# A hybrid RWKV-7 and gated-linear-attention step: the decay low-rank product as one rounded product over stacked parts, and the Gram relay issued from two engines

## The chip, the cores and the metric

The kernel runs on the 8 cores of one Trainium2 chip, one program per core with its own inputs. The metric is the device time in microseconds of the slowest core of one execution. Engines are named as in the profile: PE is TensorE, PEld its weight load, DVE VectorE, ACT ScalarE, POOL GpSimd, SP SyncE.

## The reference, cut to what matters

One decoder layer runs over a prompt of 1024 tokens and over 8 single new tokens (one for each core). Two mixers work on the same normalised input `xn`, are gated and summed, and a SwiGLU feed-forward layer follows. Two places matter here.

```python
# GLA: the forget gate of each head comes from a product of rank 16
g_lo  = xn @ w_in[:, gl0:gl0 + 16]                      # 16 columns
log_a = log_sigmoid(g_lo @ gla_a2 + gla_ab) / 16        # 4 heads x 128 keys
S = diag(exp(sum log_a)) S + k^T v                      # chunked over the tokens

# RWKV-7: per head, token by token
S_t = S_{t-1} (diag(w_t) - kk_t^T (a_t * kk_t)) + v_t^T k_t
o_t = S_t r_t
```

The kernel computes the RWKV-7 recurrence in chunks of 64 tokens, and each chunk needs the inverse of a unit triangular 64 x 64 matrix made of the products of its keys (the Gram matrix).

## The kernel before, in words

Every core holds all tokens up to its own 128 (padded in front), plus its sample token. Arrays lie with channels on the partitions and 1026 tokens along the free axis, cut into three pieces of 342 (`XB`; `TB` is the same with 341 at the end). The kernel has four stages: norm and the first low-rank projections (to about 54 us), four GLA heads (to about 266 us), eight pairs of RWKV-7 heads (to about 940 us), output projection and feed-forward layer.

**Split products.** The large projections are done with operands rounded to the type `F32R`: a weight tile and an input tile each become a high part (a rounding copy) and a low part (the remainder), and a product is three products, high x high, high x low and low x high (`split_mm`, line 612). All other products have plain `F32` operands; the trace shows each of them as two records. Rounding the weights is done by ACT (`weight_high`, line 1128 on), the remainder by DVE (line 1445) or POOL (`pair_low`, L547).

**The decay product.** `GLO` holds the 16 low-rank inputs of all tokens, copied from PSUM by ACT (L1180). `GA2` holds the 16 x 128 weights of one head in its first 16 partitions; POOL clears the other rows once (line 552) and SP loads each head's weights (L437, and line 452 for head 0), after the decay product of the head before is done. `decay(h)` (line 664) is three F32 products of 128 x 128 by 342 columns; head 0 does it behind the second tile of values, the others in `meanwhile` (line 696) at the end of the head before. ACT then takes the three banks (`decay_exponents`, line 1188), DVE makes running sums (`decay_sums`, line 1507), ACT two exponentials of 1024 columns (`decays`), and only then goes on to empty the banks of values that PE is filling.

**The order of the work** is written out by hand: each engine has its own program, and semaphores join them. PE interleaves the chunk steps of pair i with the projections of pair i + 1 (`PRODUCTS`, `COST` and `SLOT` place them), and fills the second phase of a pair (`chunk_products`, line 861) with projection pieces at fixed places (`KEYS_FIRST`, `KEYS_AT`, `KEYS_AFTER`).

**The Gram relay.** PE makes the Gram matrices of all 16 chunks and 2 heads, DVE masks them into `GL` in two halves by chunk (L1704, semaphore `gram_ready`). The diagonal 16 x 16 blocks have to be spread over the partitions, one block on each, and for that they go through DRAM. SP does it in `relay(i)` (line 458), in this order:

- wait for both halves of `GL`; store it in two DMAs of 64 partitions each (L463); wait until both have landed;
- load the 16 x 16 blocks, one to a partition (L466); DVE inverts them in 18 small steps (`block_inverses`, line 1664, first step L1669);
- store the inverses (L471); wait; load them back in two DMAs (L478, semaphore `relay_c`);
- DVE expands them to `X_` (L1743, semaphore `x_dense`), POOL to `Y` (L586). PE waits for `x_dense` (line 988) before the first level of the block inversion. What PE has to do before that wait is fixed by the lists above.

```python
                if i:                     # SP, line 496, for pair i
                    relay(before)         # the relay of pair i - 1
                    sp.wait_ge(done[2], JOB[2, ("G", before)])
                pair_part(i, "G", W_G, W_LORA)      # 512 KB of gate weights, L432
```

**ACT in the second phase of a pair** (`second_phase`, line 1339): the last piece of the V mix, values by tokens (`VTT`, half 0), queries by tokens (`AT`, half 0 and half 1, line 1356), `VTT` half 1, then keys by tokens, each behind a PE transpose.

Of the kernel before, what the change touches and what calls it, by code (L numbers as in the profile page):

```python
# [171 lines left out]
def hybrid_step(nc, xT, xo, gains, consts, w_lo, w_glo, mu_lo, w_gla, w_gla2, glapar, w_pair, par,  # L172
                gla_s, wkv_s, w_o, w_gu, w_d, yT, shT, wkvp, glap, wkvs, glas):
    with ExitStack() as ctx:
# [35 lines left out]
        WVH, WVL = rounded("wv_high", ws_at + 2048, 2 * D), rounded("wv_low", ws_at + 4096, 2 * D)  # L210
        WGH, WGL = rounded("wglo_high", END - 2 * D, D), rounded("wglo_low", END - D, D)
# [66 lines left out]
        GLO = at(take(XC), XC)  # L278
# [65 lines left out]
        entry_low, glo_done, glo_ready = sem("entry_weights_low_ready"), sem("glo_done"), sem("glo_ready")  # L344
        pair_lo = sem("pair_weights_low_ready")
# [5 lines left out]
        gs_loaded, g_clear = sem("gla_state_loaded"), sem("gla_low_rank_rows_cleared")  # L351
# [57 lines left out]

        block = ctx.enter_context(nc.Block())  # L410

        @block.sync
        def _(sp):
# [20 lines left out]
            for h in range(GH):  # L434
                if h:
                    sp.wait_ge(done[2], JOB[2, ("g decay", h - 1)])
                    sp.dma_start(GA2[0:16, :], w_gla2[h, :, :]).then_inc(gw_loaded["A2"], 16)  # L437
# [12 lines left out]
                if h == 0:  # L450
                    sp.wait_ge(g_clear, 1)
                    sp.dma_start(GA2[0:16, :], w_gla2[0, :, :]).then_inc(gw_loaded["A2"], 16)
# [5 lines left out]
            def relay(i, meanwhile=None):  # L458

                sp.wait_ge(gram_ready, i * 2 + 2)  # L460
                for e in range(2):
                    half = gram_dram[e * BLK * PITCH // 2:(e + 1) * BLK * PITCH // 2]
                    sp.dma_start(half.rearrange("(c x) -> c x", x=4 * PITCH)[:, 0:CR * CR]  # L463
                                 .rearrange("c (p t) -> p c t", t=CR), GL[64 * e:64 * e + 64, :, :]).then_inc(relay_g, 16)
# [16 lines left out]
            for i in range(NP):  # L481
# [14 lines left out]
                if i:  # L496
                    relay(before)
                    sp.wait_ge(done[2], JOB[2, ("G", before)])
                pair_part(i, "G", W_G, W_LORA)
# [41 lines left out]
        def _(pool):  # L541
# [9 lines left out]
            pool.wait_ge(entry_low, 2)  # L551
            nc.gpsimd.memset(GA2, 0.0).then_inc(g_clear, 1)
            pool.wait_ge(xn_ready, KT)
            pool.dma_start(shT[:, :, :], XR[:, :, T - 1:TS]).then_inc(shift_stored, 16)
            nc.gpsimd.tensor_copy(XO, XR[:, :, O0 - 1:XC]).then_inc(own_ready, 1)
            for h in range(GH):
                if h == GH - 1:
                    pair_low(0, "V")
                pool.wait_ge(g_sp, h * (NG + 1) + 1)
                if h:  # L560
                    pool.wait_ge(g_stored, 32 * h)
                pool.dma_start(GS0, gla_s[h, :, :]).then_inc(gs_loaded, 16)
                pool.wait_ge(g_sp, h * (NG + 1) + NG + 1)
                pool.dma_start(glap[h, :, :], SP[0]).then_inc(g_stored, 16)
                pool.wait_ge(g_s1, h + 1)
                pool.dma_start(glas[h, :, :], GS0).then_inc(g_stored, 16)
# [41 lines left out]
        def _(pe):  # L608
# [55 lines left out]
            def decay(h):  # L664
                if h == 0:
                    pe.wait_ge(glo_ready, 3)
                pe.wait_ge(gw_loaded["A2"], h * 16 + 16)
                for b, (c0, n) in enumerate(TB):
                    pe.wait_ge(out_of[b], JOB[b, ("g decay", h)] - 1)
                    mm(bank[b][:, 0:n], GA2, GLO[:, c0:c0 + n], True, True).then_inc(done[b], 1)  # L670
# [448 lines left out]
        def _(act):  # L1119
# [14 lines left out]

            def gla_high_values(h):
# [42 lines left out]
            for b, (c0, n) in enumerate(XB):  # L1178
                act.wait_ge(glo_done, b + 1)
                nc.scalar.copy(GLO[:, c0:c0 + n], bank[5 + b][:, 0:n]).then_inc(glo_ready, 1)  # L1180
            for b in FULL:
# [36 lines left out]
            for h in range(GH):  # L1218
# [17 lines left out]
                if h + 1 < GH:  # L1236
                    gla_high_keys(h + 1)
                else:
# [100 lines left out]
            def second_phase(i):  # L1339
# [14 lines left out]
                for hf in range(2):  # L1354
                    act.wait_ge(at_done, i * 2 + hf + 1)
                    by_tokens(AT, hf, bank[QUERIES_BANK[hf]], 1.0).then_inc(at_ready, 1)
                act.wait_ge(done[1], JOB[1, ("VT", i)])
# [69 lines left out]
        def _(dve):  # L1427
# [65 lines left out]
            for b in FULL:  # L1493
                shift(LO, b, "lo", N_T0, MULO[:, 1:2], b + 1)
            gla_low_keys(0)
# [435 lines left out]
```

## Time and profile before

| | us |
|---|---|
| Median of 3 runs | 1096.01 (1094.33 to 1097.32) |
| The profiled execution, its own time | 1092.72 |
| Its span on the slowest core (core 0), first to last instruction | 1090.9 |
| Spans of the 8 cores | 1068.0 to 1090.9 |
| PE busy, core 0 | 1001.1 (92%) |
| DVE / ACT / POOL busy, core 0 | 469.2 / 321.2 / 139.8 |
| Granted TensorE clock, mean, core 0 to core 7 | 0.93, 0.93, 0.92, 0.93, 0.95, 0.94, 0.95, 0.94 |

A granted clock of 1 is 2.4 GHz and of 0.5 is 1.2 GHz. A busy matmul engine is not the whole story: the row of the page that matters is the chain of work that ended last, which is followed back from the last instruction, at each step to what released it. "Issue" in it is time in which the engine waited for nothing that the profile names. A releaser is inferred, so where an engine resumes within a tenth of a microsecond of an instruction that it is coded to wait for, that instruction is taken as what released it. Idle time of an engine matters only where PE waits for what comes out of it. Core 0 is meant unless another core is named.

### The profile page before, as it was taken

How to read it: one execution, taken by the hardware profiler on the slowest of the kernel's cores; microseconds unless marked ns; L12 is line 12 of the kernel's file. 1: busy time of each engine (PE TensorE's matmuls, PEld its weight loads, DVE VectorE, ACT ScalarE, POOL GpSimd, SP SyncE). 2: the span in 40 equal slices, each digit the busy share in tenths (PEclk: the TensorE clock that was granted, in tenths of full speed). 3: DMA queues.
4: the chain of work that ended last, by engine and by line, in shares of the span. 5: the costliest groups of instructions: out<-in, count | busy, mean ns of one | idle time of the engine just before them, and what ended most of it. 6: DMA issues, size and time to landing. Idle time of an engine off the chain costs nothing.

```text
span 1090.9 us, 27233 instructions; the slowest of 8 cores (1068.0 to 1090.9 us)
## 1 busy us (share of the span) xinstructions
PE 1001.1 (92%) x12400; PEld 887.5 (81%) x12400; DVE 469.2 (43%) x1045; ACT 321.2 (29%) x552; POOL 139.8 (13%) x83
## 2 busy tenths in 40 slices
PE   5999999998898998899899999889999977789996
PEld 3988989898798698598589688688688777689996
DVE  1824343523363563654654555554454543310001
ACT  5442333322540431431441431431331320110010
POOL 0000000000121311311311311311320310000000
PEclk9899999999798899999899899899799898599998
DMA  9311222211111111121121130130232077079752
GB/s 263 116 59 49 83 68 64 69 44 57 60 26 41 61 37 32 61 37 32 61 37 32 62 66 3 61 65 3 62 84 80 5 163 229 11 239 304 249 183 50
DMA packets 74516, 90.23 MB, mean 83 GB/s; under 512 B 54160, under 2 KB 57440, under 8 KB 72224
## 3 DMA queue, kind: packets, MB, share of 16 engines
q1 hardware_dynamic: 73456, 86.37, 27.3%
q0 software_dynamic: 944, 2.11, 0.6%
q8 instruction: 98, 1.61, 0.6%
q14 instruction: 18, 0.15, 0.0%
HBM read 80.06 MB, written 8.40 MB: 81 GB/s over the span
## 4 chain that ended last, share of the span: by engine, by line
PE 80%; DVE 9%; issue 5%; DMA 3%; ACT 3%; SPq 0%; DVEq 0%; ACTq 0%
PE bank L610 78%; ACT phase L1126 1%; DMA gram_relay<-phase 1%; DVE phase L1617 1%; DMA phase<-gram_relay 1%; PE bank L920 1%; DVE phase L1612 1%; DVE phase L1487 1%; DMA phase<-in_xT 1%; ACT L1122 1%; PE bank L896 0%; DVE phase L1779 0%; DVE phase L1628 0%; PE bank L884 0%; DVE phase L1677 0%
## 5 line engine op out<-in xcount | busy, mean ns | idle before, releaser
L610 PEld LDWEIGHTS bank<-phase 64*64 64x64 f32 (+2 forms) x4504 | 175.7, 140 | 84.0 <-issue 44.0
L610 PE MATMUL bank<-phase 64*64 64x64 f32 (+3 forms) x4504 | 217.9, 233 | 22.2 <-DVE phase L1628 12.4
L610 PE MATMUL bank<-phase,kept 64*64 64x64 f32 (+2 forms) x2368 | 209.6, 263 | 11.3 <-ACT phase L1126 8.3
L610 PEld LDWEIGHTS bank<-phase,kept 64*64 64x64 f32 (+1 forms) x2368 | 179.2, 167 | 27.1 <-issue 12.1
L610 PE MATMUL bank<-x_parts,wk_high 128*128 128x342 f32 x624 | 155.6, 333 | 11.2 <-issue 6.7
L610 PE MATMUL bank<-kept 128*128 128x129 f32 (+3 forms) x752 | 142.2, 328 | 10.4 <-DVE phase L1487 3.2
L610 PEld LDWEIGHTS bank<-kept 128*128 128x128 f32 (+1 forms) x752 | 104.8, 203 | 27.0 <-issue 6.1
L610 PEld LDWEIGHTS bank<-x_parts,wk_high 128*128 128x128 f32 x624 | 107.1, 192 | 15.9 <-issue 7.2
L1126 ACT ACTIVATE phase<-bank,kept 128x342 f32<-128x342 f32 (+2 forms) x120 | 62.2, 535 | 185.6 <-PE bank L610 185.0
L610 PE MATMUL bank<-kept,phase 64*64 64x64 f32 (+2 forms) x2072 | 94.0, 234 | 23.1 <-issue 22.7
L610 PEld LDWEIGHTS bank<-kept,phase 64*64 64x64 f32 (+2 forms) x2072 | 87.1, 148 | 27.1 <-issue 25.5
L610 PE MATMUL bank<-x_parts,wv_high 128*128 128x342 f32 x384 | 106.8, 363 | 0.0
L610 PE MATMUL bank<-wv_high,x_parts 128*128 128x256 f32 (+1 forms) x544 | 100.2, 284 | 1.7 <-ACT phase L1207 1.7
L610 PE MATMUL bank<-x_parts,wk_low 128*128 128x342 f32 x312 | 101.0, 324 | 0.0
L1126 ACT ACTIVATE phase<-phase 128x1025 f32<-128x1025 f32 (+4 forms) x93 | 76.3, 834 | 67.2 <-DVE phase L1823 37.7
L1126 ACT ACTIVATE phase<-bank 128x512 f32<-128x512 f32 (+1 forms) x102 | 45.3, 478 | 143.6 <-PE bank L610 93.1
L610 PEld LDWEIGHTS bank<-wv_high,x_parts 128*128 128x128 f32 (+1 forms) x544 | 80.9, 182 | 3.6 <-ACT phase L1207 2.1
L610 PE MATMUL bank<-wv_low,x_parts 128*128 128x256 f32 (+1 forms) x288 | 79.2, 280 | 0.0
L610 PEld LDWEIGHTS bank<-x_parts,wv_high 128*128 128x128 f32 x384 | 67.9, 204 | 5.6 <-issue 0.5
L1628 DVE SCALAR_TENSOR_TENSOR phase<-bank,phase 128x64 f32<-128x64 f32 x128 | 36.0, 281 | 83.4 <-PE bank L610 82.3
L610 PE MATMUL bank<-x_parts,wv_low 128*128 128x342 f32 x192 | 64.3, 335 | 0.0
L610 PEld LDWEIGHTS bank<-x_parts,wk_low 128*128 128x128 f32 x312 | 59.8, 192 | 0.0
(149 smaller groups left out, 948.4 us busy)
## 6 DMA issues: line engine op xcount, KB each, us to landing
kept<-in_w_gu SPq DMA_DIRECT2D x44, 512.0 KB, 20.3
kept<-in_w_pair SPq DMA_DIRECT2D x32, 512.0 KB, 4.6
kept<-in_w_d SPq DMA_DIRECT2D x8, 1408.0 KB, 10.0
kept<-in_w_gla SPq DMA_DIRECT2D x8, 1024.0 KB, 5.4
phase<-in_xT SPq DMA_DIRECT2D x8, 513.0 KB, 9.8
kept<-in_w_gla SPq DMA_DIRECT2D x8, 512.0 KB, 5.5
gram_relay<-phase SPq DMA_DIRECT2D x16, 256.0 KB, 3.9
kept<-in_w_o SPq DMA_DIRECT2D x8, 512.0 KB, 5.4
```

Source lines behind the costliest of these rows:

```text
L610: return nc.tensor.matmul(out, lhsT, rhs, start=start, stop=stop)
L920: last = nc.tensor.transpose(bank[TOKENS_BANK[m]][:, c * P:(c + 1) * P], src[:, (4 * (m % 2) + c) * P:(4 * (m % 2) + c + 1) * P], IDF)
L1122: nc.scalar.add_instruction(mybir.InstLoadActFuncSet(name=nc.get_next_instruction_name(), act_func_set_id=which, ins=[], outs=[]))
L1126: return nc.scalar.activation(out, in_, func, bias=bias, scale=scale)
L1487: ins = V_.scalar_tensor_tensor(dst[:, c0:c0 + m], bank[b][:, 0:m], rest, t0[:, c0:c0 + m], ALU.mult, ALU.add)
L1612: V_.scalar_tensor_tensor(K, K, par1(P_KK), EM, ALU.mult, ALU.mult).then_inc(kk_ready, 1)
L1617: V_.tensor_tensor(AR0, K[:, 0:T].rearrange("p (c t) -> p c t", t=CR), EP[:, :, 0:CR], ALU.mult).then_inc(ar_ready, 1)
L1628: V_.scalar_tensor_tensor(SS[(c + 1) % 2], bank[3][:, 0:HD], DC[:, c:c + 1], NS[:, c, :], ALU.mult, ALU.add).then_inc(s_ready, 1)
```

## The change

The decay product gets rounded operands. `w_glo` and `w_gla2` are laid out on the host with the same 16 columns or rows at 0, 32 and 64. ACT's copy of `GLO` now rounds; DVE replaces partitions 32 to 63 by the remainder (three instructions, once). Each head's `GA2`, now 128 rows in one DMA, is rounded by ACT into `GA2P`, and POOL replaces partitions 64 to 127 by the remainder. One product over the stacked rows then gives high x high, low x high and high x low, and `decay(h)` is three rounded products. POOL's clearing of `GA2` goes away. SP's wait for the weights of the next head is for POOL's remainder instead of PE's decay product.

In the relay, SP stores only the first half of `GL`; ACT stores the second half, between the two halves of its queries by tokens. And SP waits for the landing of the inverses (`relay_c`) before it issues the 512 KB of gate weights that were issued right behind them.

```diff
+        GLO_AT, GA2P_AT = PHASE + 11712, PHASE + 12744
+        GLO, GA2P = rounded("glo_parts", GLO_AT, XC), rounded("gla_low_rank_parts", GA2P_AT, P)
...
-        GLO = at(take(XC), XC)
...
         @block.sync
...
                 if h:
-                    sp.wait_ge(done[2], JOB[2, ("g decay", h - 1)])
-                    sp.dma_start(GA2[0:16, :], w_gla2[h, :, :]).then_inc(gw_loaded["A2"], 16)
+                    sp.wait_ge(g2_lo, h)
+                    sp.dma_start(GA2, w_gla2[h, :, :]).then_inc(gw_loaded["A2"], 16)
...
                 if h == 0:
-                    sp.wait_ge(g_clear, 1)
-                    sp.dma_start(GA2[0:16, :], w_gla2[0, :, :]).then_inc(gw_loaded["A2"], 16)
+                    sp.wait_ge(entry_low, 2)
+                    sp.dma_start(GA2, w_gla2[0, :, :]).then_inc(gw_loaded["A2"], 16)
...
             def relay(i, meanwhile=None):
                 sp.wait_ge(gram_ready, i * 2 + 2)
-                for e in range(2):
-                    half = gram_dram[e * BLK * PITCH // 2:(e + 1) * BLK * PITCH // 2]
-                    sp.dma_start(half.rearrange("(c x) -> c x", x=4 * PITCH)[:, 0:CR * CR]
-                                 .rearrange("c (p t) -> p c t", t=CR), GL[64 * e:64 * e + 64, :, :]).then_inc(relay_g, 16)
+                sp.dma_start(gram_half(0), GL[0:64, :, :]).then_inc(relay_g, 16)
                 sp.wait_ge(relay_g, i * 32 + 32)
...
                 if i:
                     relay(before)
                     sp.wait_ge(done[2], JOB[2, ("G", before)])
+                    sp.wait_ge(relay_c, i * 32)
                 pair_part(i, "G", W_G, W_LORA)
...
+        def gram_half(e):
+            half = gram_dram[e * BLK * PITCH // 2:(e + 1) * BLK * PITCH // 2]
+            return half.rearrange("(c x) -> c x", x=4 * PITCH)[:, 0:CR * CR].rearrange("c (p t) -> p c t", t=CR)
...
         @block.gpsimd
...
-            pool.wait_ge(entry_low, 2)
-            nc.gpsimd.memset(GA2, 0.0).then_inc(g_clear, 1)
+            def decay_weights_low(h):
+                pool.wait_ge(g2_hi, h + 1)
+                nc.gpsimd.tensor_tensor(GA2P[64:128, :], GA2[64:128, :], GA2P[64:128, :].bitcast(F32), ALU.subtract
+                                        ).then_inc(g2_lo, 1)
...
+            pool.wait_ge(own_ready, 1)
+            decay_weights_low(0)
             for h in range(GH):
...
                 pool.dma_start(GS0, gla_s[h, :, :]).then_inc(gs_loaded, 16)
+                if h + 1 < GH:
+                    decay_weights_low(h + 1)
...
         @block.tensor
...
             def decay(h):
                 if h == 0:
-                    pe.wait_ge(glo_ready, 3)
-                pe.wait_ge(gw_loaded["A2"], h * 16 + 16)
-                for b, (c0, n) in enumerate(TB):
+                    pe.wait_ge(glo_low, 3)
+                pe.wait_ge(g2_lo, h + 1)
+                for b, (c0, n) in enumerate(XB):
                     pe.wait_ge(out_of[b], JOB[b, ("g decay", h)] - 1)
-                    mm(bank[b][:, 0:n], GA2, GLO[:, c0:c0 + n], True, True).then_inc(done[b], 1)
+                    mm(bank[b][:, 0:n], GA2P, GLO[:, c0:c0 + n], True, True).then_inc(done[b], 1)
...
         @block.scalar
...
+            def decay_weights_high(h):
+                act.wait_ge(gw_loaded["A2"], h * 16 + 16)
+                if h:
+                    act.wait_ge(done[2], JOB[2, ("g decay", h - 1)])
+                nc.scalar.copy(GA2P, GA2).then_inc(g2_hi, 1)
...
                 nc.scalar.copy(GLO[:, c0:c0 + n], bank[5 + b][:, 0:n]).then_inc(glo_ready, 1)
+            decay_weights_high(0)
...
                     gla_high_keys(h + 1)
+                    decay_weights_high(h + 1)
...
                 for hf in range(2):
                     act.wait_ge(at_done, i * 2 + hf + 1)
                     by_tokens(AT, hf, bank[QUERIES_BANK[hf]], 1.0).then_inc(at_ready, 1)
+                    if hf == 0:
+                        act.wait_ge(gram_ready, i * 2 + 2)
+                        act.dma_start(gram_half(1), GL[64:128, :, :]).then_inc(relay_g, 16)
...
         @block.vector
...
             for b in FULL:
                 shift(LO, b, "lo", N_T0, MULO[:, 1:2], b + 1)
+            for b, (c0, n) in enumerate(XB):
+                dve.wait_ge(glo_ready, b + 1)
+                low = GLO[32:64, c0:c0 + n]
+                V_.tensor_tensor(low, bank[5 + b][32:64, 0:n], low.bitcast(F32), ALU.subtract).then_inc(glo_low, 1)
             gla_low_keys(0)
...
     w_glo = np.zeros((D, P), np.float32)
-    w_glo[:, 0:16] = w[:, gl0:gl0 + 16]
+    for row in (0, 32, 64):
+        w_glo[:, row:row + 16] = w[:, gl0:gl0 + 16]
+    w_gla2 = np.zeros((GH, P, DK), np.float32)
+    for row in (0, 32, 64):
+        w_gla2[:, row:row + 16] = a["gla_a2"][0].reshape(16, GH, DK).transpose(1, 0, 2)
```

## Rows read from the trace of the kernel before

**Rows 1.** The profile's page: chain of work that ended last, shares by engine.
```profile
PE 80%; DVE 9%; issue 5%; DMA 3%; ACT 3%; SPq 0%; DVEq 0%; ACTq 0%
```

**Rows 2.** Busy time by stretch, TensorE: busy (count), granted clock, DMA share, GB/s.
```profile
88.20:93.90 5.70, 5.70 (x38) 1.00 0.01 3
416.30:419.80 3.50, 3.48 (x65) 0.54 0.00 0
```

**Rows 3.** Timeline of TensorE around the decay products (start, us, engine, line, operation).
```profile
61.78 1.89 PE L610 MATMUL bank<-phase 128*128 128x342 f32 x6
...
74.10 0.51 PE L610 MATMUL bank<-wv_high,x_parts 128*128 128x256 f32 x2 [1.43 <-ACT phase L1207]
...
108.19 1.71 PE L610 MATMUL bank<-phase 128*128 128x342 f32 x5
...
109.76 0.54 PE L610 MATMUL bank<-wv_high,x_parts 128*2 128x256 f32 x1
```

**Rows 4.** Timeline of ScalarE in GLA heads 0 and 1.
```profile
53.53 1.39 ACT L1180 COPY phase<-bank 128x342 f32<-128x342 f32 x3
...
62.55 1.70 ACT L1126 ACTIVATE phase<-bank,kept 128x342 f32<-128x342 f32 x3 [3.03 <-PE bank L610]
...
101.95 0.28 ACT L1126 ACTIVATE phase<-bank 128x129 f32<-128x129 f32 x1 [1.62 <-PE bank L610]
```

**Rows 5.** Timeline of SyncE's DMA issues, pairs 1 and 3.
```profile
391.58 1.44 SPq L463 DMA_DIRECT2D gram_relay<-phase  x2
396.43 0.38 SPq L466 DMA_DIRECT2D phase<-gram_relay  x1
407.21 0.33 SPq L471 DMA_DIRECT2D inverse_relay<-phase  x1
409.25 1.32 SPq L478 DMA_DIRECT2D phase<-inverse_relay  x2
410.61 38.00 SPq L432 DMA_DIRECT2D kept<-in_w_pair  x5
...
553.07 1.32 SPq L463 DMA_DIRECT2D gram_relay<-phase  x2
559.24 0.38 SPq L466 DMA_DIRECT2D phase<-gram_relay  x1
569.44 0.33 SPq L471 DMA_DIRECT2D inverse_relay<-phase  x1
```

**Rows 6.** Timeline of ScalarE, pair 1.
```profile
393.17 1.08 ACT L1126 ACTIVATE phase<-bank 128x512 f32<-128x512 f32 x2
395.28 1.57 ACT L1126 ACTIVATE phase<-bank 128x512 f32<-128x512 f32 x3 [1.03 <-PE bank L896]
```

**Rows 7.** DMA landings by line: L463 in pair 1, L478 in pair 1, L478 in pair 6.
```profile
DMA to landing us min/median/max: 3.6/3.9/4.2
...
DMA to landing us min/median/max: 3.3/4.2/5.1
...
DMA to landing us min/median/max: 3.2/3.2/3.3
```

**Rows 8.** Timelines of VectorE and GpSimd, pair 1.
```profile
399.87 0.59 DVE L1669 TENSOR_TENSOR phase<-kept,phase 128x128 f32<-128x128 f32 x1 [0.89 <-DMA phase<-gram_relay]
...
414.99 1.23 DVE L1743 TENSOR_TENSOR kept<-phase,kept 128x1024 f32<-128x1024 f32 x1 [4.47 <-DMA phase<-inverse_relay]
...
397.87 2.35 POOL L547 TENSOR_TENSOR wk_low<-kept,wk_high 128x1024 fp32r<-128x1024 f32 x1 [9.55 <-ACT wk_high L1133]
```

**Rows 9.** The chain that ended last, in order of time: pairs 1 and 2.
```profile
413.58 2.74 issue
416.32 24.15 PE bank L610 x657
...
494.82 1.71 issue
496.54 22.74 PE bank L610 x657
```

More of the change, by code:

```diff
@@ L277, in hybrid_step @@
         GKS, GA2 = at(take(128), 128), at(take(128), 128)
-        GLO = at(take(XC), XC)
+        assert o <= GLO_AT
         o = wb_at + WP
@@ L344, in hybrid_step @@
         entry_low, glo_done, glo_ready = sem("entry_weights_low_ready"), sem("glo_done"), sem("glo_ready")
+        glo_low = sem("glo_low_ready")
         pair_lo = sem("pair_weights_low_ready")
@@ L350, in hybrid_step @@
                      "K": weights_loaded["K"], "Q": weights_loaded["R"]}
-        gs_loaded, g_clear = sem("gla_state_loaded"), sem("gla_low_rank_rows_cleared")
+        gs_loaded = sem("gla_state_loaded")
+        g2_hi, g2_lo = sem("gla_low_rank_high_ready"), sem("gla_low_rank_low_ready")
         g_abs, g_en, g_ln = sem("gla_abs_done"), sem("gla_exp_done"), sem("gla_ln_done")
@@ L1883 @@
                                            tiles(w, gb0 + h * DV + 128, 128)], 1) for h in range(GH)]),
-        "w_gla2": np.stack([a["gla_a2"][0][:, h * DK:(h + 1) * DK] for h in range(GH)]),
+        "w_gla2": w_gla2,
         "glapar": np.concatenate([a["gla_ab"][0].reshape(GH, DK).T, a["gla_norm_g"][0].reshape(VT, P).T], 1),
```

## The prediction

> **What bounds the kernel now.** I read the page first. Its chain of work that ended last is PE for 80%, with DVE 9%, "issue" 5%, DMA 3% and ACT 3% [rows 1]. So the time is PE's own work plus the places where PE has to wait. The change touches PE's work (the decay products) and one wait that comes once in every pair (the Gram relay). I then read the chain in order of time. In each pair a piece of "issue" stands just before a block of 657 matmuls: 2.74 us in pair 1 and 1.71 in pair 2 [rows 9], and such a piece stands in all eight pairs. The timeline says what it is: in pair 1 DVE's expansion of the block inverses runs 414.99 to 416.22, and PE resumes at 416.32 [rows 8, 9]. PE's work before it is fixed, so the relay's delays and savings reach the end one for one, as long as some of the wait is left. The reader should look at the relay as a chain of its own: SP stores 391.58, load of blocks 396.43, DVE's inverses stored 407.21, loads back 409.25, expansion 414.99 [rows 5, 8]. DVE idled 0.89 us for the blocks and 4.47 us for the inverses, so nothing in this chain has slack to give.
>
> **Part 1, the decay product.** In heads 1 to 3 the three F32 products start at 108.19 and the next work at 109.76, so 1.57 us [rows 3]. Three rounded products of 342 columns cost 3 x 5.70/38 = 0.45 us [rows 2]. The saving is 1.1 us a head, 3.3 us in all, and it is on the path, since PE is the chain there and its next work follows at once. In head 0 PE saves as much on its three products (six records from 61.78), but behind them it waits 1.43 us for ACT [rows 3]. ACT takes the three banks from 62.55 to 64.25, each when PE has it [rows 4]. With faster products ACT can start some 0.4 us sooner and then is bound by its own three copies, and everything up to 74.10 moves by 0.4 us. **Sum: -3.7 us.** Ends: -3.3 (head 0 gives nothing) and -4.4 (it gives the full 1.1).
>
> What it adds is covered. DVE's three remainders cost at most ACT's 1.39 us for the copies that they follow [rows 4]. With ACT's rounding and POOL's remainder of 128 columns they are done by about 57 us, 4 us or more before the product at 61.78. Were that cover gone, head 0 would pay as much as they are late. In later heads ACT's extra copy (0.28 us for 129 columns) stands before a gate copy that waits 1.62 us for PE [rows 4]. POOL's part stands between two DMA issues and is asked for 9 us later. SP's DMA is 64 KB instead of 8, and its other wait lets the next head's value weights start earlier, which nobody waits for. I price these at nothing.
>
> **Part 2, the second store from ACT.** In pair 1 SP issues both stores in 1.44 us, the first lands after 3.6 us and the second after 4.2, and the load of blocks follows 4.85 us after the start [rows 5, 7]. This is so in five pairs (4.85 to 4.88). In the other three it takes 5.97 to 6.19 us, as 6.17 in pair 3 [rows 5]. ACT reaches its new store only when it has written values and queries by tokens, at 393.17 + 1.08 = 394.25, which is 2.67 us after SP's start [rows 6]. It can't be sooner, because the first of these waits for PE's last V piece. If a store by itself lands after 3.6 us, as the first one does, both have landed 6.27 us after SP's start: **+1.4 us** in five pairs, and +0.2 on average in three. Together +7.6 us. Ends: with 4.2 instead of 3.6 the late store costs +12.4. The low end is +5.2: ACT's issue might be as short as the 0.38 us of the block load, 0.3 us less in each of eight pairs [rows 5]. The issue itself (SP's takes 0.7) fits into the 1.03 us that ACT idles before its next copy at 395.28 [rows 5, 6]. If it took longer, the two transposes and the rounding of K weights queued behind it would be late, and with them POOL's remainder and DVE's scored values.
>
> Something comes back. From the load of blocks to the store of inverses it is 10.78 us in pair 1 and 10.20 in pair 3 [rows 5]. In pair 1 DVE starts at 399.87, while POOL's subtraction runs to 400.22, and DVE's first step takes 0.59 us [rows 8]. Pair 3's later landing misses that. Four pairs (1, 2, 4, 5) are like pair 1 and will be like pair 3: 4 x -0.58 = **-2.3 us** (ends 0 and -2.3).
>
> The Trainium skill ("Trainium Kernel Development and Optimization", Key Constraints) says that DMAs of all issuing queues share the same 16 DMA engines, so that a second issuer saves only the sequencer's issue time. By that rule the most there is to gain is 0.7 us a pair, 5.6 us in all, and only with both issues at the same moment.
>
> **Part 3, the held weight load.** The gate weights are issued at 410.61, 1.36 us behind the loads back of the inverses [rows 5]. In pair 1 the last of these lands 5.1 us after its issue, in pair 6 after 3.3 [rows 7]. From their first issue to DVE's expansion it is 5.74 us in pair 1 [rows 5, 8] and 3.97 in pair 6; the other five of pairs 0 to 6 lie between, and the mean of the seven is 4.98. If the weights are to blame for all of it, holding them gives 7 x 1.0 = 7.0 us. If for nothing, 0, and pair 6 speaks for that, as it had the weights behind it too. I take the middle, **-3.5 us**. Pair 7 is not held back from anything. The cost: the wait blocks SP for 4 us per pair. Behind it stand loads that wait for PE anyway (five issues stretch over 38 us, rows 5) and the gate weights, which PE needs a whole pair later. Nothing.
>
> **Part 4, the clock.** After its 2.74 us wait in pair 1 PE takes 24.15 us for the 657 matmuls, after 1.71 us in pair 2 only 22.74 [rows 9]. For the first 3.5 us of the slow block the granted clock was 0.54, nearly all at the lower level, 1.2 GHz [rows 2]. That costs 1.4 us. In pairs 1, 2, 4 and 5 the wait changes by 1.4 - 0.6 - 0.5 = +0.3 us. Pair 2 moves to 2.0, between the two cases shown. Ends: +2.8 (pair 2 and one more fall) and -4.2 (pairs 1, 4 and 5 recover). I take half a pair, **+0.7**.
>
> **Sum:** -3.7 + 7.6 - 2.3 - 3.5 + 0.7 = -1.2 us. The profiled execution took 1092.72 us, 3.3 us less than the median of the runs. I carry the difference over to the median: 1096.0 - 1.2 = 1094.8 us. About 0.3% (3.3 us) is what a measurement of this kernel can tell from no change.
>
> **Rivals.**
> - *The two parts of the relay change don't cancel, and it ends slower.* Place: ACT's store, 2 us behind the old one. Price: +7.6, none back from DVE or the held load, and two more pairs with the low clock, +2.8, less 3.7 for the decay product: +6.7, 1102.7 us. For it: the timing of ACT is plain in the rows, and pair 6 is quick with the weights behind it. It decides from a net relay delay of 0.9 us a pair on, since eight of these are 3.7 + 3.3 us, the decay's saving and the 0.3%. Chance 0.25.
> - *The held weights were the bound.* Then all seven loads back take 3.97 us: -3.7 + 7.6 - 2.3 - 7.0 = -5.4, and two of the three charged pairs come back to the full clock, -2.8: -8.2, 1087.8 us. For it: the spread of the loads back; against it pair 6. Chance 0.21.
> - *The second issuer saves its issue time.* ACT would have to issue beside SP: -0.7 x 8, with -3.7 and -3.5, gives -12.8, 1083.2 us. That is the most the rule of the skill would give. Against it stands ACT's timeline. Chance 0.03.
> - *The decay product doesn't get cheaper.* If the rounded products took as long as the F32 ones, 3.7 us come back: +2.5, 1098.5 us. Against it: every other product of this type costs 0.15 us. Chance 0.04.
>
> **How the numbers follow.** My forecast (both sides nearly cancel, 1091.6 to 1099) has 0.47, with the last rival inside "same". Faster is 0.21 + 0.03 and a sliver of the forecast, 0.26; slower is 0.25; same is 0.49. The range reaches halfway into the first two rivals, 1088.5 to 1101.5.
>
> **What would show it.** In the profile after: decay products about 0.45 us apart from start to end, with head 0 gaining less than the others. The load of blocks 6.2 to 6.4 us after SP's store, alike in all pairs; if it is below 5 us, part 2 is wrong. 10.2 us from there to the store of inverses. The loads back near 4.0 us if the weights had been in the way, near 5.0 if not. The 657-matmul blocks show the clock: 22.7 or 24.2 us. The prediction is wrong if ACT issues before 392.3 us of the old timeline, if the issue holds ACT for over 1 us, or if PE's wait before the expansion doesn't follow the relay.

## The result, and the profile after

The kernel before took 1094.69 us and the changed one 1089.06 us (medians of 22 runs each). The ratio after to before is 0.9939, with a 95% interval of 0.9915 to 0.9962: **0.6% faster**, where "no change" at 1094.8 us was forecast. The time is inside the range, the kind of result is not the forecast one.

In some executions the cores of one die run slower at a lower granted clock; the ratios and the core means below leave such executions out, the medians do not, and the traces of the kernel before (here) and of e5 each show one.

```profile
die 0 (median of its cores): 1090.0 us, clock 0.931
die 1 (median of its cores): 1076.5 us, clock 0.944
```

The time is that of the slowest of 8 cores, which scatters. So the experiments are also compared by the **core mean**: the spans of the 8 cores averaged, and then averaged over the runs. It was 1081.4 us before and 1074.1 after, each within 0.4: -7.3 us. The sum of the prediction was -1.2.

Three more numbers are read from each kernel's trace, over all 8 cores. The **relay sum** is the time from SP's first Gram store to DVE's expansion, added over the eight pairs: 181.4 us before, 181.8 after. So both relay edits together gave nothing inside the relay. The **rest** is the seven stretches between the expansion of one pair and the Gram store of the next: 393.9 and 391.2 us. The GLA stage, from the first values of the sample token to the last head's outer product, took 211.3 and 207.7 us, on every core the same.

The page of the kernel after (its slowest core, own time 1081.45 us), TensorE's busy row and the chain that ended last:

```profile
PE 997.7 (92%) x12388; PEld 884.0 (82%) x12388; DVE 469.2 (43%) x1048; ACT 321.3 (30%) x556; POOL 141.6 (13%) x86
...
PE 78%; DVE 8%; issue 7%; DMA 3%; ACT 2%; POOL 0%; SPq 0%; DVEq 0%; POOLq 0%
```

PE has 12 records less (12400 before): twelve F32 products, each shown as two records, became one each. The chain is of the same kind as in [rows 1].

The decay product. Timeline of TensorE on core 0, head 0 and then the end of head 0's stage (start, us, engine, line, operation):

```profile
63.50 0.64 PE L624 MATMUL bank<-glo_parts,gla_low_rank_parts 128*128 128x342 f32 x3
...
67.77 0.51 PE L624 MATMUL bank<-wv_high,x_parts 128*128 128x256 f32 x2 [0.81 <-ACT phase L1228]
...
109.50 0.74 PE L624 MATMUL bank<-glo_parts,gla_low_rank_parts 128*128 128x342 f32 x3
110.08 0.28 PE L624 MATMUL bank<-wv_high,x_parts 128*2 128x256 f32 x1
```

From the three products' start to the next work it is 0.58 us instead of 1.57 [rows 3]. That is 1.0 us in each of heads 1 to 3. Head 0, from its first values of the sample token to the outer product, gained 0.4 us.

The store from ACT. Timelines of SP, ACT and DVE on core 0, pair 2:

```profile
468.71 0.59 SPq L469 DMA_DIRECT2D gram_relay<-phase  x1
474.19 0.38 SPq L471 DMA_DIRECT2D phase<-gram_relay  x1
484.36 0.33 SPq L476 DMA_DIRECT2D inverse_relay<-phase  x1
486.44 1.30 SPq L483 DMA_DIRECT2D phase<-inverse_relay  x2
490.60 0.34 SPq L440 DMA_DIRECT2D kept<-in_w_pair  x1
...
470.31 0.59 ACT L1140 ACTIVATE phase<-bank 128x512 f32<-128x512 f32 x1
470.74 0.59 ACTq L1381 DMA_DIRECT2D gram_relay<-phase  x1
470.79 0.59 ACT L1140 ACTIVATE phase<-bank 128x512 f32<-128x512 f32 x1
...
477.02 0.58 DVE L1698 TENSOR_TENSOR phase<-kept,phase 128x128 f32<-128x128 f32 x1 [0.91 <-DMA phase<-gram_relay]
```

The two copies of 512 columns are the values by tokens (470.31) and the first half of the queries (470.79); in ACT's program the store stands behind both. ACT issues it at 470.74, 2.03 us after SP: 0.05 us before the second copy even starts, and 0.64 us before it ends. The load of blocks follows 5.48 us after SP's store, against 4.85 in [rows 5]. The inverses take 10.17 us (484.36 - 474.19), as in pair 3 of [rows 5] and not as in its pair 1. The gate weights (490.60) now wait for the inverses' landing.

The chain that ended last, in order of time, pair 1 on core 0 (start, us, what):

```profile
413.47 1.42 issue
414.90 22.92 PE bank L624 x657
```

In [rows 9] this pair had 2.74 us of waiting and a block of 24.15 us. Over the 8 cores 17 of the 55 blocks that the chain shows in one piece took over 23.5 us before, 7 of 45 after. Of the 17, 11 (of 28 blocks) stand on cores 0 to 3 and 6 (of 27) on cores 4 to 7.

### The profile page after: what moved, and what is told of

Read it like the earlier page. It is cut to its first block, busy times and chain, and to the rows that moved or that the text cites. A ratio compares the mean times of both kernels' runs of the same rounds, so it can differ in the third digit from the quotient of the medians.

```text
span 1079.5 us, 27230 instructions; the slowest of 8 cores (1060.9 to 1079.5 us)
## 1 busy us (share of the span) xinstructions
PE 997.7 (92%) x12388; PEld 884.0 (82%) x12388; DVE 469.2 (43%) x1048; ACT 321.3 (30%) x556; POOL 141.6 (13%) x86
## 4 chain that ended last, share of the span: by engine, by line
PE 78%; DVE 8%; issue 7%; DMA 3%; ACT 2%; POOL 0%; SPq 0%; DVEq 0%; POOLq 0%
PE bank L624 76%; DMA gram_relay<-phase 1%; ACT phase L1140 1%; DMA phase<-gram_relay 1%; DVE phase L1646 1%; DVE phase L1641 1%; PE bank L934 1%; DVE phase L1512 1%; DMA phase<-in_xT 1%; DVE phase L1808 1%; ACT L1136 0%; DVE phase L1657 0%; DVE phase L1711 0%; DVE phase L1706 0%; DVE phase L1703 0%
## 5 line engine op out<-in xcount | busy, mean ns | idle before, releaser
L624 PEld LDWEIGHTS bank<-phase 64*64 64x64 f32 (+1 forms) x4480 | 173.5, 143 | 80.8 <-issue 40.5
L624 PE MATMUL bank<-phase 64*64 64x64 f32 (+2 forms) x4480 | 213.1, 235 | 20.1 <-DVE phase L1657 9.9
L624 PE MATMUL bank<-phase,kept 64*64 64x64 f32 (+2 forms) x2368 | 212.2, 265 | 10.5 <-ACT phase L1140 7.4
L624 PEld LDWEIGHTS bank<-phase,kept 64*64 64x64 f32 (+1 forms) x2368 | 180.7, 167 | 27.0 <-issue 14.3
L624 PE MATMUL bank<-kept 128*128 128x129 f32 (+3 forms) x752 | 144.5, 331 | 13.3 <-ACT phase L1140 4.0
L624 PE MATMUL bank<-kept,phase 64*64 64x64 f32 (+2 forms) x2072 | 89.3, 225 | 17.0 <-issue 16.6
L624 PEld LDWEIGHTS bank<-kept,phase 64*64 64x64 f32 (+2 forms) x2072 | 82.4, 140 | 21.1 <-issue 19.5
```

The costliest lines, as they stand in the source:

```text
L624: return nc.tensor.matmul(out, lhsT, rhs, start=start, stop=stop)
```

## The experiments

"Ratio" is to the kernel before, of the device time, with its 95% interval. "Core mean" is the difference to the kernel before in the runs beside it (1081.4, 1081.9, 1080.9 and 1080.5 us for the four groups e1 to e4, e5 to e8, e9 to e12, e13 and e14), each uncertain by about 0.8 us. "Stall" is the time in which PE waited for nothing that the trace names, "issue", between pairs 6 and 7 (mean of the cores). "Long" counts the blocks of 657 matmuls over 23.5 us, as the 24.15 us one of [rows 9], whose first 3.5 us had a granted clock of 0.54 [rows 2].

| kernel | ratio | core mean | relay sum | rest | stall | long |
|---|---|---|---|---|---|---|
| before | 1 | 0 | 181.4 | 393.9 | 1.4 | 17 of 55 |
| after | 0.9939 [0.9915, 0.9962] | -7.3 | 181.8 | 391.2 | 0.4 | 7 of 45 |
| e1 decay product alone | 0.9938 [0.9908, 0.9968] | -6.9 | 181.2 | 393.4 | 0.0 | 11 of 56 |
| e2 ACT's store alone | 1.0008 [0.9982, 1.0034] | +3.1 | 186.3 | 393.5 | 1.7 | 15 of 48 |
| e3 held weights alone | 0.9961 [0.9935, 0.9987] | -4.3 | 179.0 | 391.8 | 1.8 | 5 of 45 |
| e4 after, ACT's store first | 0.9896 [0.9866, 0.9926] | -12.3 | 177.2 | 389.1 | 0.1 | 2 of 49 |
| e5 before, 128-row GA2 load | 1.0003 [0.9969, 1.0038] | -1.4 | 181.4 | | | |
| e6 e1 with SP's old wait | 0.9944 [0.9919, 0.9970] | -8.4 | 179.8 | 390.3 | 0.0 | 9 of 55 |
| e7 both relay edits, F32 decay | 0.9990 [0.9964, 1.0015] | -0.4 | 183.4 | 393.6 | 1.9 | 5 of 43 |
| e8 after, ACT's store later | 1.0063 [1.0036, 1.0089] | +6.4 | 194.9 | 390.1 | 0.2 | 4 of 29 |
| e9 e1 with 12 small products | 0.9999 [0.9975, 1.0023] | -3.1 | 182.3 | 394.7 | 1.7 | 14 of 52 |
| e10 before with 12 small products | 1.0009 [0.9982, 1.0037] | +0.7 | 180.7 | 393.3 | 1.3 | 8 of 54 |
| e11 e4, K weights first too | 0.9892 [0.9855, 0.9929] | -16.8 | 172.5 | 389.5 | 0.5 | 1 of 33 |
| e12 e4 with F32 decay | 0.9946 [0.9919, 0.9972] | -5.3 | 176.6 | 392.2 | 1.7 | 7 of 45 |
| e13 e4 with 12 small products | 0.9912 [0.9880, 0.9944] | -7.7 | 177.4 | 393.0 | 2.2 | 9 of 46 |
| e14 e11 with 12 small products | 0.9824 [0.9792, 0.9856] | -17.0 | 169.7 | 390.2 | 2.1 | 1 of 31 |

### The parts one by one: e1, e2, e3 and e7

e1 is the kernel after with SP's two stores as before, no store from ACT and no hold. e2 is the kernel before with only the second store moved to ACT. e3 is the kernel before with one line:

```diff
                     sp.wait_ge(done[2], JOB[2, ("G", before)])
+                    sp.wait_ge(relay_c, i * 32)
```

> The kernel before with the decay product of the change alone; the relay and the weight load as before. Theory (the parts add up, and the decay product gives what was summed): 3.7 us faster, ratio 0.9966; in the profile the rounded products of heads 1 to 3 leave 1.1 us less between the outer product and the sample values, head 0 moves by about 0.4 us, and the load of blocks still follows SP's store by 4.85 us (5.8 to 6.2 in pairs 3 and 6). Rival (the decay product brings most of the 0.6%): 6 us or more faster, and something else in the GLA stage must be shorter.

> The kernel before with the second Gram store issued by ScalarE, the weight load not held. Theory (ACT's queue issues the store 2.0 us after SP's, while its own previous copy is still running, and it lands 3.5 us later, so 0.6 us later than before in ordinary pairs; 0.6 us come back in VectorE's 18 steps, which miss GpSimd's subtraction): time within 0.2% of before, load of blocks 5.5 us after SP's store, 10.2 us from there to the store of inverses, loads back as slow as before (4.6 us on average to the expansion). Rival (ScalarE's store is late as predicted, 1.4 us): 6.3 us from store to block load and about 4 us slower, ratio 1.004. Rival (the store from a second queue brings the gain): over 0.3% faster.

> The kernel before with the one added wait: SyncE issues the gate weights only when the inverses have landed. Theory (the weights stood in the way of the loads back, and shorter PE waits keep the clock up): loads back to expansion 4.0 to 4.1 us instead of 4.6 on average over pairs 0 to 6, fewer blocks of 657 matmuls at 24.2 us, together 3 to 5 us faster, ratio 0.996. Rival (the tail of the loads back has other causes, such as instruction fetches): still 4.5 us or more, and time within 0.1%.

e1 brought -6.9 us, though its GLA stage shows just the -3.6 that were priced. e2 cost +3.1, where its two terms (+7.6 and -2.3) make +5.3. In its trace the load of blocks follows 5.93 us after SP's store on average, 5.25 before: 8 x 0.68 = +5.4 us. e3 brought -4.3 us. Its wait from the loads back to the expansion fell from 4.65 to 4.38 us, -2.2 us in eight pairs. Fewer long blocks come with it, and the mean granted clock of its runs was 0.941 against 0.938; by the table's 5 of 45 against 17 of 55 they are worth another 2 us, against the 42 of 217 of the four kernels that have the same stores and loads back (e1, e6, e9, e10) 0.8 us.

e7 is e2 and e3 together:

> Both relay parts (ScalarE's store and the held weights) with the F32 decay product of before. Theory (the parts add up: +1 to +3 us for the store, -4 to -5 us for the hold): 0.997 to 1.000 of before, mean over the cores 1 to 2 us lower. Rival (the two help each other through the clock): below 0.995.

It stands at -0.4 us. The two relay edits nearly cancel, and the changed kernel's gain comes with the decay product.

### Where ACT's store stands: e4 and e8

```diff
+                act.wait_ge(gram_ready, i * 2 + 2)
+                act.dma_start(gram_half(1), GL[64:128, :, :]).then_inc(relay_g, 16)
                 first_phase(i, SLOTS + 1)
...
-                    if hf == 0:
-                        act.wait_ge(gram_ready, i * 2 + 2)
-                        act.dma_start(gram_half(1), GL[64:128, :, :]).then_inc(relay_g, 16)
```

That is e4; ACT idles there, waiting for PE's last V piece. In e8 the store stands behind the second half of the queries (`if hf == 1`).

> The changed kernel with ScalarE's Gram store moved ahead of the last piece of the V mix, where ScalarE idles for 4.8 us, so that both halves are issued at the same moment. Theory A (each queue works off its own 1024 pieces in about 1.8 us and two queues do so side by side): both land 3.6 us after the issue, the load of blocks follows after 3.7 us, 1.8 us sooner than in the changed kernel; VectorE then starts under GpSimd's subtraction, which gives back 0.6 to 1 us; net 0.8 to 1.2 us a pair, 6 to 9 us faster than the changed kernel, ratio to before about 0.986. Theory B (the 16 DMA engines share the work whichever queue it comes from, so only the 0.6 us of issue is saved): load of blocks after 4.2 us, VectorE no faster than before, net 0.3 to 0.6 us a pair against before; ratio to before about 0.990.

> The changed kernel with ScalarE's Gram store moved behind the second half of the queries by tokens, about 1.6 us later. Theory (the relay is the path in every pair, so each us there is paid, and longer PE waits are followed by the low clock): load of blocks 7.1 us after SyncE's store, PE's wait before the expansion 1.6 us longer in each pair, more blocks of 657 matmuls at 24.2 us; 13 us slower than the changed kernel from the waits and up to 11 us from the clock, ratio to before 1.006 to 1.016. Rival (PE's wait is covered by something else by then): within 5 us of the changed kernel.

e4 is faster than both kernels, at 1078.76 us. Timelines of SP and ACT on core 3, pair 2:

```profile
467.82 0.60 SPq L469 DMA_DIRECT2D gram_relay<-phase  x1
472.21 0.38 SPq L471 DMA_DIRECT2D phase<-gram_relay  x1
...
467.82 0.63 ACTq L1374 DMA_DIRECT2D gram_relay<-phase  x1
```

Both are issued in the same moment, and the load of blocks follows after 4.39 us here, 4.52 in the ordinary pairs on average. One queue took 4.86. So the second queue gains 0.34 us, less than the 0.6 us that one issue takes. The Trainium skill ("DMA: Bandwidth & Descriptors", Issuing engines are not separate DMA queues) says that a second issuer can save only the issue time; that agrees, and here it is an upper bound. In e8 ACT issues 3.71 us after SP on core 0, and the blocks load 3.45 us after that: a store that lands alone takes 3.45 us from ACT's issue, as in the kernel after (474.19 - 470.74). Here too the issue comes with the start of the copy that the store stands behind in the program, the second half of the queries, and not with its end. Timeline of ACT on core 0, pair 2, in e8:

```profile
474.36 0.60 ACT L1140 ACTIVATE phase<-bank 128x512 f32<-128x512 f32 x1 [1.03 <-PE bank L910]
474.37 0.60 ACTq L1381 DMA_DIRECT2D gram_relay<-phase  x1
```

### DVE's inverses beside POOL's subtraction: e11

```diff
                 act.dma_start(gram_half(1), GL[64:128, :, :]).then_inc(relay_g, 16)
+                if i + 1 < NP:
+                    pair_high(i + 1, "K")
                 first_phase(i, SLOTS + 1)
...
                 keys_by_tokens(0)
-                if i + 1 < NP:
-                    pair_high(i + 1, "K")
                 keys_by_tokens(1)
```

> Kernel e4 (the changed kernel with ACT's store ahead of its last V piece), and ACT also rounds the next pair's K weights right behind that store, where it idles over 4 us, instead of behind the keys by tokens. POOL's subtraction then starts some 2 us after the store and is over after 4.5, before the blocks land at 7.4. Theory (shared port of DVE and POOL): DVE's first step takes 0.18 us instead of 1.42, the time from the load of blocks to the store of inverses falls from 11.12 to 10.2 us, 0.9 us in each of seven pairs: 6 us less than e4, core mean 1063, ratio to before 0.984. Rival (the 1.42 us are the step's own, as the first after a landing): still 11.1, core mean 1069 as e4, ratio 0.990.

Timelines of GpSimd and VectorE on core 0, pair 2, first of e4 and then of e11:

```profile
469.44 2.35 POOL L553 TENSOR_TENSOR wk_low<-kept,wk_high 128x1024 fp32r<-128x1024 f32 x1 [9.55 <-ACT wk_high L1147]
...
470.61 1.42 DVE L1697 TENSOR_TENSOR phase<-kept,phase 128x128 f32<-128x128 f32 x1
```

```profile
463.96 2.37 POOL L553 TENSOR_TENSOR wk_low<-kept,wk_high 128x1024 fp32r<-128x1024 f32 x1 [5.12 <-ACT wk_high L1147]
...
469.57 0.38 DVE L1697 TENSOR_TENSOR phase<-kept,phase 128x128 f32<-128x128 f32 x1
```

In e4 the blocks land earlier, DVE meets POOL's subtraction, and its first step lasts until 472.03, a quarter microsecond after POOL's end at 471.79. In e11 POOL is done at 466.33 and the step takes 0.38 us. The inverses take 10.15 us instead of 11.12 in the pairs with quick stores. The Trainium skill ("SBUF — State Buffer", SBUF: two separate sides) calls the port pair that these two engines share an exclusive lock; the rows agree. So against the kernel before, e4 gave back in DVE (11.12 us against 10.78) as much as the second queue had won in the store (4.52 against 4.86).

### What the decay product brings beyond its stage: e5, e6, e9, e10, e12, e13, e14

With the rounded decay product a kernel is quicker than without it by 6.9 us (e1 to before), 6.9 (after to e7) and 7.0 (e4 to e12). Only 3.6 us lie in the GLA stage. e5 and e6 ask whether the wider DMA or SP's other wait does it:

> The kernel before, with only the weights of the decay product loaded as 128 rows (zeros below row 16) instead of 16; products, copies and relay as before. The run with the decay part alone was faster by more than the 3.6 us that its GLA stage shows. Theory A (the rest comes from the DMA side: the longer load changes which of the later relay stores of a pair have stragglers, 5.8 to 6.2 us instead of 4.85): about 2 to 3 us faster than before, and the slow stores stand in other pairs than 0, 3 and 6. Theory B (the rest is chance or belongs to the engines): time within 0.1% of before, slow stores in pairs 0, 3 and 6.

> The decay part alone, but SyncE waits for the decay product of the head before as it did, instead of for GpSimd's remainder. Theory (the earlier wait only moves the loads of value weights, which nobody waits for): the same as the decay part alone, 0.993 to 0.997 of before. Rival (the early loads take other traffic out of the way): 3 us slower than the decay part alone, near 0.9965.

> Kernel e4 with the old F32 decay product, so both relay changes with ACT's store first, on the kernel before. It says what the decay product is worth in the presence of the rest. If only its GLA stage counts, e4 is 3.6 us quicker than this: core mean 1072.8, ratio 0.993. If it brings its gain in the pair stage too (fetches, clock), as between e1 and before, 6.9 us: core mean 1076, ratio 0.996.

Neither does: e5 stands at before, within its error, with the same slow stores (pairs 0, 3 and 6), and e6 at e1 or better. e9, e10, e13 and e14 lengthen PE's list again with products of 2 columns, whose results the real ones overwrite:

```diff
+                    mm(bank[b][:, 0:2], GA2P, GLO[:, c0:c0 + 2], True, True)
                     mm(bank[b][:, 0:n], GA2P, GLO[:, c0:c0 + n], True, True).then_inc(done[b], 1)
```

In e10 they are F32 products, so PE has 12424 records; in the other three they are rounded, and PE has 12400, as in the kernel before.

> The decay product alone, as in e1, with three more rounded products of 2 columns per head ahead of the real ones (they write columns that the real ones overwrite). The trace must show 12400 matmul records again, as in the kernel before, where e1 has 12388. Theory (instruction fetches): in e1 the packets of the instruction queue, 16 KB each, fall at other places of the Gram stores, because PE's list of instructions got shorter. With the old length they fall where they fell: the stores of pairs 0, 3 and 6 take 5.8 to 6.2 us to the load of blocks again (e1: pairs 3 and 6 under 5.2 on most cores), the sum of the eight at 42.0 us instead of e1's 41.0, and the pair stage loses what e1 had won beyond its GLA stage, some 3 us: core mean 1077.5 against e1's 1074.5, ratio to before 0.9965. The 12 small products themselves cost under 1 us, seen in the GLA stage. Rival (the shorter GLA stage or the host layout does it, not the length of the list): stores as in e1, core mean 1074.5 to 1075.5, ratio 0.994.

> The kernel before, with three F32 products of 2 columns per head ahead of the decay products: 24 matmul records more (12424), nothing else. Theory (instruction fetches): the fetches fall elsewhere, so the pattern of slow stores changes (another set of pairs than 0, 3 and 6), and each store with a packet of the instruction queue 2.2 to 2.8 us behind its start is slow. The time may go either way, by some 0 to 3 us beyond the cost of the small products (1 to 2 us in the GLA stage). Rival (the places are set by something else, as the data or the DMA's addresses): pairs 0, 3 and 6 stay the slow ones at 5.97 to 6.19 us.

> Kernel e4 with the small rounded products of e9, so that PE's list of instructions is as long as with the F32 decay product (12400 matmul records). The GLA stage costs 1.1 us more than in e4 (seen in e9: 208.8 against 207.7 us). Theory (what the decay product brings beyond its GLA stage comes from the shorter list): all of it is lost, as in e9; core mean as e12, 1075.6, less the 2.5 us that are left of the GLA saving: 1073 us, ratio 0.993. The stores of pairs 4 and 7 are as quick as in e12, 4.5 us. Rival (the rest of e12's disadvantage has another cause, since e12's stores were all quick): core mean 1070, ratio 0.990 or better.

> Kernel e11 with the same filling. In e11 the stores of pairs 4 and 7 take 6.1 and 6.2 us to the load of blocks (4.5 in the other six), with a packet of the instruction queue 1.6 or 3.3 us behind their start on the slow cores. Theory (fetches decide): with the longer list the packets fall as in e12, all eight stores at 4.5 to 4.7 us, the relay sum 169.2 instead of 172.5 us; less the 1.1 us of the small products core mean 1062, ratio 0.983. Rival (it is the stores of these pairs themselves, the earlier rounding of K weights for one): pairs 4 and 7 stay above 5.5, core mean 1065.3, ratio 0.990.

The small rounded products cost 1.1 us in the GLA stage (208.8 against 207.7 us). e9 and e13 lost 3.8 and 4.6 us, so some 3 us more: what the decay product had brought beyond its stage was gone. e14 lost nothing against e11, and e10, whose small F32 products lengthen the first three heads alone by 2.9 us, stands at +0.7: filling can also win something elsewhere. Two things moved with the list's length.

**Stores.** The DMA view shows a queue "instruction" with packets of 16 KB, each about 1 us on one of the 16 engines. Whether a Gram store is slow goes by where such a packet falls. In the six kernels with both stores on SP's queue (before, e1, e3, e6, e9, e10), 90 of the 136 stores with such a packet beginning 1.0 to 4.2 us behind them took over 5.3 us, and 6 of the 248 others. Pair 4 of core 0, the 5 us that begin 1.1 us behind SP's store, in e11 (packets, MB, share of 16 engines), where the blocks were loaded 6.65 us after the store:

```profile
q1 hardware_dynamic: 1040, 0.26, 33.6%
q10 hardware_dynamic: 1040, 0.26, 24.5%
q8 instruction: 1, 0.02, 1.3%
```

and the same in e14, loaded after 4.82 us (the first packets of the load are in it):

```profile
q1 hardware_dynamic: 1314, 0.28, 37.0%
q10 hardware_dynamic: 1040, 0.26, 24.4%
q14 instruction: 1, 0.01, 0.4%
```

In the kernel before, the stores of pairs 0, 3 and 6 took 5.78, 5.94 and 5.97 us on average, the other five 4.86. In e1 pairs 3 and 6 took 5.28 and 4.86, and pairs 4 and 7 a little more than before, 5.27 and 5.24. In e9, at the old length, they took 5.95 and 5.94 again. In e10 the slow ones were pairs 2, 3 and 6 at 5.27, 5.28 and 5.10. In e11 they were pairs 4 and 7 at 6.11 and 6.21, in e14 no pair's average was over 4.62. In e4 pairs 4 and 7 took 5.85 and 6.12, in e13 4.53 and 4.62. A packet at the very end of the store's own packets did no harm in the kernel before (4.82 to 4.88 us). So the length of PE's list moves the slow stores: e1 and e9, e4 and e13, e11 and e14 differ in the small products alone, as do the kernel before and e10. That it is the length and not the 1.1 us by which the small products shift everything behind them is seen in e9: its GLA stage is 2.5 us shorter than before, its list as long, and pairs 3 and 6 are slow as before.

**PE's own stall.** The chain that ended last, from pair 6's expansion on, in e13 (core 0) and then in e4 (core 3):

```profile
794.52 0.74 issue
795.26 5.51 PE bank L624 x156
800.77 0.00 issue
800.77 4.83 PE bank L624 x128
805.60 0.56 issue
806.16 4.69 PE bank L624 x127
810.86 0.15 issue
811.00 8.55 PE bank L624 x250
819.55 1.41 issue
```

```profile
796.51 1.03 issue
797.54 14.89 PE bank L624 x424
812.42 0.38 issue
812.80 8.09 PE bank L624 x233
```

The first piece is the wait for the expansion. Behind it e13 stops twice within and once behind the block, 0.56, 0.15 and 1.41 us, where e4 stops once for 0.38. The stalls split all traces but e5's in two: in the nine kernels with 12400 or 12424 records PE stalls 1.3 to 2.2 us here on average, in the six with 12388 it stalls 0 to 0.5 us. That PE waits for its instructions there is my reading; that the length of its list decides is what the runs show. Not all of the stall is won: in the same stretch the short kernels' waits for another engine (mostly DVE) are 2.2 to 3.2 us where the nine have 0.3 to 0.9. The whole stretch from pair 6's expansion to pair 7's store still took 55.6 to 57.2 us in the six and 57.7 to 58.6 in the nine. In the three pairs of kernels with and without the rounded product it is shorter by 1.5 (e1), 2.2 (after) and 1.5 us (e4).

e14 is the fastest kernel, at 1073.05 us, though by core mean it equals e11. The small products and the stall cost 1.1 + 1.6 us, the quick stores give 2.8, and what it wins is on the slowest core: e11's slowest core stands 11.5 us above its mean, e14's 7.5.

## Why the prediction missed

**Which chain bounds, right; that its delay shows in one wait, not.** The time followed the relay: from e4 over the kernel after to e8, which differ in the place of ACT's store alone, the relay sum rises by 4.6 and 13.1 us and the core mean by 5.0 and 13.7. PE's wait before the expansion, taken alone, did not follow it, which the prediction had named as a sign of being wrong. It was 2.00 us a pair before and 1.41 after, with a relay as long in sum, and 0.80 in e8. Where ACT stores late, PE also waits for ACT's copies earlier in the relay: 0.39 us a pair after, 0.47 in e2, 0.54 in e7 and 1.79 in e8, against 0.12 before.

**The decay product's own stage, right.** Forecast -3.7, measured -3.6, head 0 by 0.4. So the parts priced at nothing cost nothing that shows.

**What the edit does to PE's instruction list, missed.** This is the step that failed. The prediction gave the decay product no effect behind the GLA stage, for which its sum has no term and the text no reason; it brought 3.3 us more, in each of three pairs of kernels (each difference uncertain by about 1 us). Of this the stretch between pairs 6 and 7, with the stall in it, is 1.5 to 2.2 us. The slow stores are 0.9 in e1, but in e4 they cost 2.9 and the gain is the same. The rest has no row of its own: long blocks fell from 7 to 2 between e12 and e4 and rose from 5 to 7 between e7 and the kernel after. A row of the prediction's own evidence belonged to it and was taken as given: the 6.17 us of pair 3 against 4.85 of pair 1 [rows 5] was counted as "the other three pairs", and not asked for its cause.

**ACT's store, the term mis-sized: +7.6 forecast, +5.9 measured in the kernel after** (5.99 - 5.25 = 0.74 us in each of eight pairs). ACT was taken to issue when its copies end, 2.67 us after SP. They do end there (470.79 + 0.59 - 468.71), but ACT issued 2.03 us after SP, as the last of them was about to start. In the five ordinary pairs that made +0.7 instead of +1.4, on average over the cores. It came nearly as low as the +5.2 of the low end, which had been reasoned from a shorter issue and so for the wrong cause. Pairs 0, 3 and 6 were not hidden behind ACT as supposed (+0.2): they took 7.30, 6.35 and 6.45 us, +1.5, +0.4 and +0.5.

**DVE's chain, right in kind.** -1.9 us against -2.3. e4 and e11 show the mechanism: 11.12, 10.78 and 10.15 us, as more or less of POOL's subtraction lies over the first step.

**The held weights, right in size.** -3.0 us (4.65 to 4.27 us) against -3.5. The rival in which they were the bound gave 1087.8 us, near the measured 1089.06, but by luck: its 3.97 us of loads back were not reached on average (4.09 in pairs 0 to 6), nor did the clock come back as it had supposed. By core mean it forecast -8.2, and -7.3 came, from a smaller store term and from the list.

**The clock, the loss not seen.** +0.7 forecast. The long blocks fell from 17 of 55 to 7 of 45; at 7 blocks a core and 1.4 us each that would be 7 x (0.31 - 0.16) x 1.4 = -1.5 us. But 11 of the 17 stand on cores 0 to 3 of that trace, at the lower clock. The four kernels with the same stores and loads back had 42 of 217 (0.19), and against these it is -0.3 us. The mean granted clock was 0.938 in both kernels (30 and 17 executions). So no more than -0.3 us is counted here. The prediction judged single pairs of one core [rows 9]. Over all kernels but e5, after waits below 1.5 us none of 372 blocks was long, after 1.5 to 2 us 14 of 136, after longer ones 101 of 159. The kernel after had the shorter waits, 1.30 us on average before the blocks counted here against 1.84. With a relay as long in sum, PE came to this wait later: it had waited 0.27 us more for ACT, and the granted clock of its work in the relay was 0.98 against 1.00 (0.81 on cores 4 and 5 in pairs 0 and 1), another 0.3 us.

The errors were -1.7 (store), -1.0 (clock), +0.4 (DVE), +0.5 (held weights) and, of the list, -1.7 for the stretch between pairs 6 and 7 (57.8 to 56.1 us, with what the clock did in it). They make -3.5 of the missing -6.1 us (-7.3 against -1.2). Between 2 and 3 us stay open, of the size of what single traces scatter; I did not find a row for them. How the packets of the instruction queue hold up a store by more than they take themselves is open too, as is the reason why the stall appears in this one stretch. No run changed the placement of the list without its length.

## What to carry to other kernels

- Here ACT's store was issued within 0.05 us of the start of the copy ahead of it in the program, not at its end: price such a store from the start of what it stands behind. Put a store where the engine idles, not where its copies happen to stand, and then ask which engine the earlier landing collides with: e4's gain came back only with e11.
- If equal steps take two different times in a regular pattern (here 4.86 and 5.9 us), find what lies on them before pricing an edit by either. A change of 12 records in the busiest engine's list moved some 3 us of a 1090 us kernel in stretches that it did not touch.
- A difference under 1% that comes with a changed instruction count should be measured again with filling instructions before it is called the edit's own. By core mean e1 gains 6.9 us and e9, with 12 small products, 3.1, of which its GLA stage explains 3.6 - 1.1 = 2.5. The ratio of e9, 0.9999, says less: it goes by the slowest core. And a filled kernel has a pattern of its own, as e14 shows, which is the fastest.

## What the runs showed of the hardware

- ACT's queue issued a DMA with the start of the copy ahead of it in the program, not with its end: issue at 470.74 and 474.37 us, the copy from 470.79 to 471.38 and from 474.36 to 474.96.
- Two stores of 256 KB in pieces of 256 bytes, from two queues in the same moment, were followed by the dependent load after 4.39 to 4.66 us, from one queue after 4.86.
- A 16 KB packet of the instruction queue amid or just behind a store's packets went with 1 to 2 us more until the dependent load (4.86 to 5.9 us from one queue, 4.5 to 6.65 us from two), though it takes about 1 us on one of 16 engines.
- PE's stall named "issue" between pairs 6 and 7 was 1.3 to 2.2 us with 12400 records or more, and up to 0.5 us with 12388.
